# Twelve more products of constants on TensorE between the output projection and the first gather

**Profiler page.** How to read it: one execution, slowest core, us unless ns; L and a number is a source line. 1 busy time by engine, 2 the same in 40 slices (tenths; PEclk the granted TensorE clock), 3 DMA queues, 4 the chain that set the end, 5 groups by cost and what they waited for, 6 DMA issues and landing times. The chain is left out here.

```text
span 1200.8 us, 16820 instructions
## 1 busy us (share of the span) xinstructions
PE 1051.9 (88%) x6966; PEld 688.0 (57%) x6966; DVE 410.6 (34%) x955; ACT 294.9 (25%) x580; POOL 97.3 (8%) x142
## 2 busy tenths in 40 slices
PE   2799999897898999889875999878897999899886
PEld 1599777784466444444424899655475544444435
DVE  0576443444325112111115432554425211111115
ACT  0574311121013111111103533544313111111114
POOL 0302000100100000000021100200001000000021
PEclk9699999998797999999986999999997999999997
DMA  9976222599462899999995454798681599999972
GB/s 278 343 238 193 87 71 70 175 295 325 164 257 98 332 420 421 421 421 419 422 369 163 125 161 156 241 324 305 216 369 36 240 421 420 421 421 420 420 323 64
DMA packets 129694, 332.19 MB, mean 277 GB/s; under 512 B 12270, under 2 KB 96270, under 8 KB 102982
## 3 DMA queue, kind: packets, MB, share of 16 engines
q1 hardware_dynamic: 115652, 304.87, 67.1%
q0 software_dynamic: 9152, 22.93, 5.7%
q10 hardware_dynamic: 4802, 3.18, 1.1%
HBM read 319.86 MB, written 26.42 MB: 288 GB/s over the span
## 5 line engine op out<-in xcount | busy, mean ns | idle before, releaser
L1636 PE MATMUL bank<-arena 128*64 128x512 f32 x768 | 230.2, 603 | 15.6 <-DMA arena<-in_w_exp_up_dram 9.6
L1636 PEld LDWEIGHTS bank<-arena 128*64 128x64 f32 x768 | 74.8, 139 | 123.6 <-issue 123.5
L1931 ACT ACTIVATE arena<-bank 128x512 f32<-128x512 f32 (+7 forms) x159 | 78.5, 525 | 195.6 <-PE bank L1604 48.1
L1636 PE MATMUL bank<-ring,arena 128*64 128x512 f32 x256 | 115.5, 605 | 12.0 <-DMA arena<-in_w_exp_up_dram 12.0
L1658 PE MATMUL bank<-ring,scratch 128*64 128x512 f32 x512 | 118.6, 606 | 1.3 <-issue 1.3
L1192 PE MATMUL bank<-hTh,wh 128*128 128x320 f32 x304 | 97.2, 320 | 10.5 <-DVE hTl L2353 9.5
L2302 DVE SCALAR_TENSOR_TENSOR scratch<-scratch,gslot,bank 128x256 f32<-128x256 f32 x32 | 21.7, 677 | 242.5 <-ACT scratch L2168 242.5
L1228 PE MATMUL bank<-hT,ring 128*128 128x320 f32 x352 | 98.0, 435 | 0.6 <-issue 0.6
L1193 PE MATMUL bank<-hTl,wh 128*128 128x320 f32 x304 | 96.1, 316 | 0.0
L1194 PE MATMUL bank<-hTh,wl 128*128 128x320 f32 x304 | 95.9, 316 | 0.0
L1228 PEld LDWEIGHTS bank<-hT,ring 128*128 128x128 f32 x352 | 66.0, 190 | 27.4 <-issue 1.3
(11 more groups left out here) (336 smaller groups left out, 1445.8 us busy)
## 6 DMA issues: line engine op xcount, KB each, us to landing
ring<-in_w_exp_down_dram SPq DMA_DIRECT2D x64, 1024.0 KB, 18.8
arena<-in_w_exp_gate_dram SPq DMA_DIRECT2D x48, 1024.0 KB, 16.2
arena<-in_w_exp_up_dram SPq DMA_DIRECT2D x48, 1024.0 KB, 18.3
ring<-in_w_ada_dram SPq DMA_DIRECT2D x44, 1024.0 KB, 9.4
ring<-in_w_exp_gate_dram SPq DMA_DIRECT2D x16, 1024.0 KB, 16.6
ring<-in_w_exp_up_dram SPq DMA_DIRECT2D x16, 1024.0 KB, 18.5
ring<-in_w_in_even_dram SPq DMA_DIRECT2D x14, 1024.0 KB, 7.1
ring<-in_w_qkv_odd_dram SPq DMA_DIRECT2D x8, 1024.0 KB, 13.8
```

What stands on the lines that cost most here:

```text
L1636: ins = pe.matmul(bank[GU_BANKS[h]][SLOTS * w:SLOTS * w + SLOTS, :].rearrange("p (w f) -> p w f", w=2), hg[:, q % 2, c, s0:s0 + SLOTS], we ...
L1931: return act.activation(dst, src, ACT.Copy)
```

**Old kernel.**

| what | value |
|---|---|
| PE (TensorE matmul) busy | 1051.9 us, 88% |
| DVE (VectorE), ACT (ScalarE) busy | 410.6 us, 294.9 us |
| HBM traffic over the span | 288 GB/s |
| L1228, output projection and others, 128x320, in 334.79 to 355.4 | 76 in 20.62 us |
| PE waits in 355 to 395: before L1234, L1253, L1552 | 2.1, 0.7, 1.3 us |
| before L1561, L1584, first L1598, first L1604 | 0.7, 1.5, 1.9, 0.5 us |
| ACT, scaling of the 8 chunks (L1962), 128x256 | 4.04 us |

**Computes.**

```python
x = x + g1 * y                                   # y: mixer output @ w_out
h = rms_norm(x, p['norm2'][layer]) * (1 + sc2) + sh2
x = x + g2 * hier_moe(h, ...)

def hier_moe(h, w_rg, b_rg, w_re, b_re, w_gate, w_up, w_down):
    p_group = softmax(x @ w_rg + b_rg);  p_top, g_top = top_k(p_group, 1)      # 1 of 4 groups
    p_in = softmax(e_logits[chosen group]);  w_top, e_top = top_k(p_in, 2)     # 2 of its 8 experts
    gate = p_top * renormalised w_top at the chosen experts, else 0
    for gi in range(N_GROUPS):                   # 8 experts a group, hidden 256
        hid = silu(x @ w_gate[gi]) * (x @ w_up[gi])
        y = y + (hid * gate) @ w_down[gi]
```

**Change tried.**

`keep_warm(k, n)` issues n matmuls of the identity with 320 columns of constants into columns 128 to 447 of the bank of tile k. Nobody reads them, and they signal nothing. In each layer there are 3 behind the output projection, 1 behind the sum of squares, 2 behind the spread of the norm, 1 behind the router product, 2 ahead of the ranks and 3 behind them: twelve. One new `claim` and one new wait (for VectorE's reading of the logits, `rt`) go with them.

```diff
                 for m in range(C):
                     project_chunk(f"out{l}", m, tile_of[f"out{l}"] + m, rhs)
                 k = tile_of[f"norm{l}2"]
+                claim(pe, tile_of[f"ht{l}"])
+                keep_warm(tile_of[f"ht{l}"], 3)
                 claim(pe, k)
                 after(pe, "dve", ("acc", f"{l}2", C - 1))
                 filled(token_squares(B(k), C - 1, True, True), k)
+                keep_warm(tile_of[f"ht{l}"], 1)
+
+            def keep_warm(k, n):
+
+                for _ in range(n):
+                    pe.matmul(B(k)[:, P:P + T], K("ident"), const[:, 0:T], start=True, stop=True)
...
                     ins = pe.matmul(B(k)[0:36, NP_:T], wr[l][:, c, :], hT[:, c, NP_:T], start=(c == 0), stop=(c == C - 1))
                 filled(ins, k)
+                keep_warm(tile_of[f"ht{l}"], 1)
                 k = tile_of[f"rt{l}"]
...
                 k = tile_of[f"rk{l}"]
+                after(pe, "dve", f"rt{l}")
+                keep_warm(tile_of[f"rt{l}"], 2)
                 after(pe, "dve", f"chosen{l}")
                 claim(pe, k)
...
                     ins = pe.matmul(B(k)[:, 96:128], K("one", n).to_broadcast([n, P]), chosen[0:n, t, :], start=(t == 0), stop=(t == 2))
                 filled(ins, k)
+                keep_warm(tile_of[f"rt{l}"], 3)
...
                 norm_spread(f"{l}2")
+                keep_warm(tile_of[f"ht{l}"], 2)
                 router(l)
                 experts(l)
```

**Forecast.** The stretch from output projection to first expert product, ahead of weight loads that keep DMA busy, was taken to set the end. Gains of 3.6 (layer 0) + 3.7 (layer 1) = 7.3 us, less about 1.5, gave 1198.8 us, range 1195.5 to 1204.

**After the run.** The edit saved 0.95% of the run time.

The changed kernel took 1193.74 us (median of 4 runs, 1192.02 to 1194.66) where the kernel before took 1206.5 us in the runs beside it: a ratio of 0.9905, 95% interval 0.988 to 0.993. Over all runs of the study the means are 1204.9 us before (61 runs, 1198.0 to 1211.2) and 1194.4 us after (10 runs), 10.5 us apart. The profiled execution had a span of 1192.1 us.

The account below looks back on a forecast made before the run.

Parts of the forecast that it names:

- the forecast's sum of 5.8: Both layers, output projection to first expert product: 7.3 us of gains, less about 1.5 us expected to stay slow.
- the clock's fall always follows a gap: TensorE between output projection and first expert product: each drop to 1.2 GHz follows waits of 2.1, 0.7, 1.3, 1.5 us.
- the stretch lies on the path: Output projection to first expert product: weight loads stopped by full buffers, the next issued at 394.97 us, so it sets the end.
- The sum for layer 0: Layer 0, if the clock holds: router product 0.9 us less, ranks about 1, gather 1.7, together 3.6 us.
- Layer 1: Layer 1, if the clock holds: router product 1.6 us, spread of the norm 0.3, ranks 0.6, gather 1.2, together 3.7.
- the 1.5 us taken off the sum: Output projection to first expert product: part of one cold stretch was expected to stay, about 1.5 us.
- the length of the stretch before the change: Gains were priced from slow steps in the profile before, such as router products of 4.91 us (layer 0) and 5.92 (layer 1).
- whatever comes off the stretch comes off the time: Behind the stretch, DMA engines stay busy nearly to the layer's end at about 420 GB/s, so its 7.3 us shorten the kernel.
- The way to a slower kernel: Clock still falls; added products overrun each layer's last two gaps by 0.6 and 1.3 us: 1208 us; slower by over 0.5%: 0.07.

**Why the time fell by more than was predicted.**

The forecast was 1198.8 us, 5.9 us less than before, with 1195.5 as the lower end. Measured were 1193.7 us, and 10.5 us between the means of all runs (1204.9 us before, 1194.4 us after). Of the 4.7 us by which that exceeds the forecast's sum of 5.8, 1.5 were taken off for a slow stretch that would stay, 0.6 lie in the length of the stretches before the change, which one execution showed too short, and 2.6 lie outside the stretches, where the forecast had nothing.

**The main cause is as forecast.** The gain comes from TensorE's clock, which with the products stays at 2.4 GHz between the output projection and the first expert product, but for one late fall in layer 1. With all twelve products at 320 columns the way from the sum of squares to the first expert product (the stretch) takes 26.7 to 26.8 us in both layers. With the products cut to 4 columns, everything else kept, it takes 30.7 and 30.2 us, the granted clock falls as before (0.63, 0.69 and 0.50 in windows where the full products give 1.00), and the kernel is back at 1203.3 us, ratio 0.9987. Against the mean stretches of the executions without the products this is worth 7.9 of the 10.5 us. The Trainium skill, "TensorE: Matmul & The Clock Gate", section "HAM oscillation — how this bites in real kernels", describes a kernel in which waits for transfers of about 3 to 5 us between groups of matmuls put the engine back to its slow level, so that the next group starts cold. The trace of before shows the same with shorter waits: the router product behind the waits of 2.1, 0.7 and 1.3 us takes 4.91 us in layer 0 and 5.92 us in layer 1, and 3.97 us at full clock.

**That the clock's fall always follows a gap** was the forecast's reading of the kernel before. It does not hold for the changed one: in layer 1 the clock fell at 914.3 us, with no wait above 0.47 us behind the output projection, and in the second execution inside the same group of products. The same steps went through without a fall in layer 0, and in layer 1 of the kernel that has the products there alone. Which of these happens is not decided by the gaps alone, and no run here shows by what.

**That the stretch lies on the path** was right. In layer 0 it became 3.61 us shorter between the two profiled executions, and the first load behind it was issued 2.98 us earlier, the start of the stretch having come 0.63 us later there. From the first expert product to the arrival of the layer's last weights it then took 224.2 to 224.4 us with the short stretch (three executions) and 224.3 and 224.4 us with the long one, in the kernel with few columns and in the one with products in layer 1 alone (the kernel before, with 225.6 to 226.9 us, is taken up below): the stage behind gives nothing of the gain back.

**The sum for layer 0** was right in each term: the router product and its neighbours up to the turning of the logits 0.94 us (forecast 0.9), the ranks up to the gather 1.04 (1.0), the gather 1.63 (1.7). **Layer 1**, measured against the same execution of before, gave 0.34 in the spread of the norm (0.3), 1.94 in the router (1.6), 1.41 in the gather (1.2), and a loss of 0.27 instead of a gain of 0.6 at the ranks, because the clock fell inside the last three products and they ended after the permutation was ready: 3.4 us against 3.7. That loss was almost all given back: in the kernel with layer 1's products alone, where the clock held there too, the stretch is 26.72 us, 0.07 us shorter than 26.79.

**The first step that failed is the 1.5 us taken off the sum**, for a part of a cold stretch that would stay. None stayed on the path: the stretches are within 0.1 us of each other in all six cases with products.

**The second is the length of the stretch before the change.** I read it from one execution. Without the products layer 1's stretch took 30.21, 31.67, 31.70, 30.19 and 30.28 us in five executions, 30.81 in the mean, since the slow level at its end lasts 6.8 us in some and 10.2 us in others; layer 0's took 30.34, 30.34, 30.71, 30.70 and 30.70, 30.56 in the mean. Against these the products give 3.84 + 4.04 = 7.9 us, where I had 7.3 and then, with the 1.5 us off, 5.8. The same page of the Trainium skill, section "What's actually happening", says that the point at which the clock rises to its full level varies from run to run with where the first matmul meets the monitor. The traces here show as much for the fall: its second one in layer 0 came 16.8 us behind the sum of squares in one execution of before and 20.1 us behind it in another.

**The third is the sentence that whatever comes off the stretch comes off the time**, with nothing said of the rest; in size it is the largest. 10.5 - 7.9 leaves 2.6 us that were gained outside the two stretches, and their cause is not shown. The traces show three places where such time lies:

- The last expert product of layer 0 took 9.1 us in two of three executions of before, at 1.2 GHz, and 6.5 us in the third and in all five executions of the other kernels.
- The weights that it waits for came 1.2 to 2.7 us later in the three of before than in those five.
- The attention of layer 1 took 240.0 us in both executions of the changed kernel and 241.8 to 242.5 in the six others. From 750 us on the clock fell once there in the changed kernel, at 801 us in the first execution, and at least twice in each of the others, in the first of before at 821 and 862.

The kernel with few columns had the early weights and the fast last product too. Its profiled execution lost part of that again behind layer 1's experts, and by its runs it was only 0.13% faster, which is not clear of nothing. So the first two places explain little of the gain. The third is the one that goes with the full products in both layers: between the profiled executions of the kernel with few columns and the changed one, 9.1 us apart, the stretches make 7.4 us and the attention 1.8. Whether the change brings this about, by moving the later stages against the clock's falls, or whether two executions are too few to tell, is open; so is what the new claim and wait do to the last weights.

**The way to a slower kernel**, products that overrun their gaps at 1.2 GHz, did occur in layer 1, in the last group only, 3.37 us instead of 1.88. It cost less than 0.1 us, since the gather behind it would have waited for VectorE's split anyway.

**What to carry to other kernels.**

Where a chain of small steps over several engines sits ahead of a bandwidth-bound stage, look at the granted clock of the steps before looking at their work: here what takes 26.7 us at full clock took 30 to 32 us. Products of constants in the gaps cost nothing here where each group was shorter than its gap, and the same number of products with 4 columns instead of 320 did not hold the clock. They are no guarantee: the clock still fell once in layer 1, at next to no cost. Price a clock effect from several executions of the kernel before, since a slow level lasted 6.8 us in some and 10.2 us in others, which moved the stretch by 1.5 us. Test such a change with the same products cut to a few columns.

**What was not expected of the hardware.**

Executions of one and the same program differ by up to 13 us (1198.0 to 1211.2 us), and the traces show part of it as places where the clock falls: a 3.7 us wait for weights ahead of a product that then runs at 1.2 GHz (9.1 us) in one execution, and a 0.33 us wait and a product at 2.4 GHz (6.5 us) in another.

The arrival of the same weights also moves. The last load for the 16th pair of layer 0 took 25.3 us from issue to landing in the first two executions of the kernel before and 22.3 us in the third. Between programs it moves without any change of issue: with the four loads issued from 588.89 to 590.21 us in the second execution of before, and from 588.92 to 590.24 in the kernel whose added products have few columns, the product that waits for them began at 615.7 and at 613.2 us, 2.5 us apart. No run here shows why.
